# Five token tiles of 300, 494, 494, 494 and 282 columns in place of four of 412 and one of 416

**Profiler page.** One profiled execution on the slowest core, in us unless ns is written; L12 is line 12 of the kernel. 1 busy time (PEld: TensorE's weight loads), 2 busy tenths in 40 slices (PEclk: granted clock), 3 DMA queues, 4 the chain that ended last, 5 costly groups with the idle time before them and its releaser, 6 DMA issues.

```text
span 2358.0 us, 33647 instructions; the slowest of 8 cores (2354.9 to 2358.0 us)
## 1 busy us (share of the span) xinstructions
PE 2328.2 (99%) x14183; PEld 1293.5 (55%) x14183; DVE 938.2 (40%) x1613; ACT 577.5 (24%) x1027; POOL 447.4 (19%) x448
## 2 busy tenths in 40 slices
PE   7999999999999999999999999999999999999997
PEld 3555555555445555555555555555555555555554
DVE  3342332463687242332453323225655634223226
ACT  4301001342575101001331010114322420110124
POOL 2300000430674000000430000005200610000015
PEclk9999999999999999999999999999999999999999
DMA  9343323257302232323243233221424144224214
GB/s 201 48 51 36 45 28 43 30 73 171 69 2 37 32 49 36 45 29 44 27 50 39 32 45 42 36 36 19 56 37 41 17 57 51 28 37 51 34 25 144
DMA packets 189239, 116.45 MB, mean 49 GB/s; under 512 B 12320, under 2 KB 186560, under 8 KB 189088
## 3 DMA queue, kind: packets, MB, share of 16 engines
q0 software_dynamic: 170048, 90.66, 30.6%
q1 hardware_dynamic: 18496, 22.78, 3.5%
q10 hardware_dynamic: 544, 0.85, 0.1%
HBM read 183.29 MB, written 14.88 MB: 84 GB/s over the span
## 4 chain that ended last, share of the span: by engine, by line
PE 94%; DMA 3%; DVE 2%; ACT 1%; POOL 1%; issue 0%; SPq 0%; DVEq 0%; POOLq 0%; ACTq 0%
PE ps L801 91%; DMA arena<-xT 2%; PE ps L889 2%; DVE arena L1119 1%; DVE arena L1134 0%; DMA arena<-vb 0%; PE ps L908 0%; DMA vb<-arena 0%; ACT arena L986 0%; ACT arena L996 0%; ACT L996 0%; POOL arena L1294 0%; ACT ps L1000 0%; POOL arena L1285 0%; POOL arena L1321 0%
## 5 line engine op out<-in xcount | busy, mean ns | idle before, releaser
L801 PE MATMUL ps<-arena 128*128 128x412 bf16 (+1 forms) x12850 | 2244.9, 337 | 6.8 <-DVE arena L1119 2.5
L801 PEld LDWEIGHTS ps<-arena 128*128 128x128 bf16 x12850 | 1253.4, 98 | 998.2 <-issue 6.5
L1126 DVE TENSOR_TENSOR arena<-arena,ps 128x412 bf16<-128x412 f32 (+1 forms) x440 | 256.4, 584 | 925.5 <-ACT arena L1015 925.4
L1015 ACT ACTIVATE arena<-ps 128x412 f32<-128x412 f32 (+1 forms) x440 | 226.3, 515 | 1342.5 <-PE ps L801 1340.1
L1134 DVE SCALAR_TENSOR_TENSOR arena<-ps,arena 128x412 f32<-128x412 f32 (+1 forms) x480 | 280.4, 586 | 243.4 <-PE ps L801 243.1
L1321 POOL TENSOR_TENSOR arena<-arena 128x412 f32<-128x412 f32 (+3 forms) x222 | 236.5, 1065 | 184.8 <-ACT arena L986 170.6
L1119 DVE SCALAR_TENSOR_TENSOR arena<-arena,ps 128x412 bf16<-128x412 f32 (+3 forms) x280 | 169.8, 635 | 80.0 <-ACT ps L1000 80.0
L986 ACT ACTIVATE arena<-arena 128x412 f32<-128x412 f32 (+1 forms) x254 | 135.5, 546 | 182.9 <-DVE arena L1134 118.2
L1285 POOL DMA_DIRECT2D arena<-ffn_w_gate x43 | 38.0, 885 | 635.7 <-PE ps L801 635.7
L1285 POOL DMA_DIRECT2D arena<-ffn_w_down x48 | 41.1, 862 | 589.5 <-PE ps L801 589.5
L1285 POOL DMA_DIRECT2D arena<-ffn_w_up x43 | 38.1, 886 | 187.2 <-PE ps L801 187.2
(11 more groups left out here) (68 smaller groups left out, 422.8 us busy)
## 6 DMA issues: line engine op xcount, KB each, us to landing
arena<-ffn_w_gate POOLq DMA_DIRECT2D x43, 512.0 KB, 8.3
arena<-ffn_w_up POOLq DMA_DIRECT2D x43, 512.0 KB, 10.1
arena<-ffn_w_down POOLq DMA_DIRECT2D x32, 512.0 KB, 9.3
yT<-arena SPq DMA_DIRECT2D x16, 412.0 KB, 4.4
arena<-ffn_w_down POOLq DMA_DIRECT2D x16, 384.0 KB, 7.7
arena<-a_w_pw POOLq DMA_DIRECT2D x12, 512.0 KB, 13.2
arena<-b_w_in POOLq DMA_DIRECT2D x12, 512.0 KB, 9.0
vb<-arena SPq DMA_DIRECT2D x8, 512.0 KB, 5.0
```

What stands on the lines that cost most here:

```text
L801: mm = e.matmul(psum[:, b, 0:w], lhs, rhs, start=(k == 0), stop=(k == len(terms) - 1))
L1015: e.activation(out=ST[:, s, 0:w], in_=psum[:, bg, 0:w], func=AF.Silu)._wait_ge(*must(produced.at(f, j, ti))).then_inc(*silued.up(f, j, ti))
L1126: e.tensor_tensor(out=HB[:, jj, t0:t0 + w], in0=ST[:, s, 0:w], in1=psum[:, bu, 0:w], op=ALU.mult)._wait_ge(*must(silued.at(f, j, ti))).the ...
```

**Starting point.**

| what | value |
|---|---|
| time, median of 3 runs | 2360.26 us |
| fastest run | 2359.09 us |
| time of the profiled execution | 2360.03 us |
| span of the profiled core | 2358.0 us (cores: 2354.9 to 2358.0) |
| TensorE busy | 2328.2 us (99%) |
| TensorE weight loads | 1293.5 us (55%) |
| VectorE busy | 938.2 us (40%) |
| ScalarE busy | 577.5 us (24%) |
| GpSimd busy | 447.4 us (19%) |
| HBM read / written | 183.29 / 14.88 MB |

**Reference program.**

```python
def swiglu(x, w_gate, w_up, w_down):
    return (jax.nn.silu(x @ w_gate) * (x @ w_up)) @ w_down

def conformer_conv_mixer(x, buf, w_pw1, b_pw1, w_dw, b_dw, ln_g, ln_b, w_pw2, b_pw2):
    h = x @ w_pw1 + b_pw1
    a, g = jnp.split(h, 2, axis=-1)
    v = a * jax.nn.sigmoid(g)
    c, new_buf = causal_dwconv(v, buf, w_dw)
    c = jax.nn.silu(layer_norm(c + b_dw, ln_g, ln_b))
    return c @ w_pw2 + b_pw2, new_buf

def short_gated_conv_mixer(x, buf, w_in, w_conv, w_out):
    bch = x @ w_in
    b_gate, c_gate, h = jnp.split(bch, 3, axis=-1)
    c, new_buf = causal_dwconv(c_gate * h, buf, w_conv)
    return (b_gate * c) @ w_out, new_buf
...
    for i in range(DEPTH):
        x = x + 0.5 * swiglu(rms_norm(x, ffn1_norm[i]), ...)
        x = x + mixer(rms_norm(x, mix_norm[i]))
        x = x + 0.5 * swiglu(rms_norm(x, ffn2_norm[i]), ...)
    return rms_norm(x, final_norm), ...
```

**Patch.** One constant changes, and with it every width and offset that the program takes from it. The last tile has 266 prompt columns and the 16 sample columns. The numbers of matmuls, norms and gates stay as they were, and the sum of the widths is 2064 in both. The convolution's own 512 column phases do not follow `TILES`. The `warm` matmuls have the width of the first tile.

```diff
-TILES = [(0, 412), (412, 412), (824, 412), (1236, 412), (1648, 416)]
+TILES = [(0, 300), (300, 494), (794, 494), (1288, 494), (1782, 282)]
 NT = len(TILES)
 LASTP = SEQ - TILES[-1][0]
 PW2_NEEDS = [(0,), (1,), (2,), (3,), (3, 4)]
```

**Outcome.** Run time stayed within half a per cent, up by 0.49%.

| what | before | after |
|---|---|---|
| time, median | 2359.68 us (4 runs) | 2371.14 us (4 runs, 2370.34 to 2372.43) |
| ratio, 95% interval | | 1.0049 [1.0036, 1.0062] |
| spans of the cores | 2354.9 to 2358.0 us | 2363.4 to 2370.4 us |
| TensorE busy on the slowest core | 2328.2 us | 2334.0 us |

The account below looks back on a forecast made before the run. The prediction took TensorE as the bound, busy 2328.2 of 2358.0 us. Steady stages 0, start +2, end +1 and other seams +1 gave 2360 + 4 = 2364 us, range 2354 to 2376.

Parts of the forecast that it names:

- The steady stages cost the same, no fixed cost per matmul appears: Steady stages: same matmul count and column sum, weight loads still hidden by narrow matmuls, so extra cost put at 0.
- The start costs 2 us, through the fourth tile's later input, which holds up ScalarE: Start: fourth tile ends 134 columns later in the input, about 2.5 us; ScalarE blocks gates behind it: about +2 us.
- set this off against the earlier arrival and called it 0: Start: first tile arrives about 1 us sooner, but narrower matmuls give about 1.1 us less work before weights land: about 0.
- The end costs 1 us: End: last tile leaves about 3.5 us less matmul time to cover the fourth tile's norm on VectorE: about +1 us.
- the gain expected from smaller applies and stores at the very end: End: the last tile's own updates, applies and store shrink, counted within the end's net of about +1 us.
- The other seams cost 1 us in all: Other stage ends: the norm sums there move forward as at the kernel's end, about +1 us in all.

**Why the prediction was right, and where its sum was wrong.**

The forecast was 2364 us, 4 us more than before, within 2354 to 2376 us. The time is 2371.14 us, 11.5 us more: the direction and the range held, and the sum was too small by two thirds. The range held because it was wide, not because the sum had found the costs: the largest one that was traced to its cause is not in it.

**The main cause.** The change moves no work; it shortens the time that TensorE spends on the first and on the last tile, and in four places something that used to be hidden under it no longer is. With the first tile alone at 300 (300, 470, 470, 412 and 412) the start took 2.35 us more and the matmul stages behind it nothing; with the last tile alone at 282 (446, 446, 446, 444 and 282) the pointwise stage of mixer A took 3.70 us more and the last stage 2.03. With the change itself, as the mean of the cores, 10.87 us were lost: 3.78 in the pointwise stage, 3.08 at the start, 2.14 in the last stage, 0.95 in the first weight group of the second FFN, 0.91 behind the last matmul; the other stages sum to 0. The largest loss that was traced to its cause is a wait for one store (the sample convolution's new state, from its single buffer) in the pointwise stage: 2.69 us, shown twice. With two buffers for the stored state the stage fell from 115.73 to 113.04 us, and with the two weight loads held behind that store, and one buffer, it fell to 113.04 us as well. Not all of it may be won: the convolution behind it then took 0.96 and 0.56 us more, as TensorE waited there for input instead (0.51 us more as well in a kernel with the same stall, so part of that can be the run). A last tile of 282 lets TensorE release the weight loads 0.94 us ahead of the store instead of 0.29, so that both loads are issued before it and not only the first; the store then holds VectorE for 6.32 us from its issue instead of 3.24 (2.75 with the loads held back), VectorE is late in emptying PSUM, and TensorE stands. The Trainium skill (DMA: Bandwidth & Descriptors, "Queues, rings and completion order") says that a DMA engine takes turns, packet by packet, between the queues that have work; by that, loads in flight on GpSimd's queue slow a store on SyncE's, and the traces agree. That the order of the issues matters so much is not stated there; the runs show it.

**The steady stages cost the same, no fixed cost per matmul appears.** Right. 8175 matmuls with the same sum of columns took 1426.54 us before and 1426.81 after. A fixed 2.5 ns is there at 282, 300, 412, 416 and 494 columns, and the weight loads stay hidden at 282.

**The start costs 2 us, through the fourth tile's later input, which holds up ScalarE.** The size was near, the mechanism was wrong. The start lost 3.08 us, and 2.35 us with tiles of 300, 470, 470, 412 and 412, where the matmul stages behind it took what they took before. All six kernels with a first tile of 300 took 154.4 to 156.8 us to the second weight group, the two with 412 and 446 took 152.8 and 153.5. But ScalarE's wait for that input fell from 5.9 to 3.3 us on the profiled cores. What grew was TensorE's wait for the squares of the tiles still landing, from 8.7 to 10.4 us on these cores and from 8.2 to 11.9 us as the mean of the eight (10.8 us in that other kernel). A first tile of 300 leaves less work to do while the next one comes; I had set this off against the earlier arrival and called it 0. With fillers of 412 columns instead of 300 the start took 156.79 us, where kernels with the change's start took 154.43 to 156.74, so work to fill the time is not what is missing there, or by less than that spread. The granted clock was at its lower level for 2.1 us of the first 60 before and 6.8 us after (mean of the cores); that cannot be the whole of it, since with tiles of 300, 441, 441, 441 and 441 it was 2.1 us as before and the start still took 2.45 us more. How much of the 3.08 us is due to it was not separated.

**The end costs 1 us.** Mis-sized: with the stores the end lost 3.05 us. The last stage lost 2.14 us, and 2.03 with the last tile alone at 282. The timelines of TensorE show the two waits on GpSimd's sums, first of the kernel before, then of the kernel after:

```profile
2338.68 5.97 PE L801 MATMUL ps<-arena 128*128 128x412 bf16 x33 [0.21 <-POOL arena L1321]
2346.42 0.35 PE L801 MATMUL ps<-arena 128*128 128x416 bf16 x1 [1.76 <-POOL arena L1321]
```

```profile
2351.18 4.22 PE L801 MATMUL ps<-arena 128*128 128x494 bf16 x33 [1.69 <-POOL arena L1321]
2357.54 0.29 PE L801 MATMUL ps<-arena 128*128 128x282 bf16 x1 [2.14 <-POOL arena L1321]
```

The first wait, for the sums of the fourth tile's norm, is the one that a short last tile uncovers: 1.69 us instead of 0.21. That the gain expected from smaller applies and stores at the very end came is not seen: 11.62 us from the last matmul to the end instead of 10.72, and with other widths 12.15 to 17.09 us in the kernels tried later. What sets the landing of those stores stays open.

**The other seams cost 1 us in all.** Mis-sized by half: about 2 us. The second FFN lost 0.95 us and the second chunk of the pointwise stage 1.09 us (what is left there without the store's wait, 113.04 less 111.95). By the traces VectorE is late in both, with a norm's applies or with the gating that stands behind them: on the profiled cores TensorE waits 0.8 us for an apply in the first and 0.95 us for a gating in the second. That is argued from the order of the instructions; no run took it away. They came with the change's widths alone: neither 300 first with 470 behind it nor 282 last with 446 ahead of it brought them. Which width of the five they take was not tried.

**What was missing.** The sum looked at TensorE, VectorE and the input, and not at what SyncE's and GpSimd's queues do when TensorE releases them earlier. 2.69 us of the pointwise stage come from that, of a mean loss of 10.87, more than any term of the sum, and on the slowest core of the profiled execution 7.4 us were lost in that stage, as TensorE's clock fell to 0.50 for 6 us right behind the stall.

**What to carry to other kernels.**

When tiles are made uneven and the sum of work stays, price each place where a tile's time covers something else: the narrow one covers less, and it also lets the loads behind it go earlier. Look for a wait with a small margin on a transfer (here a store that held VectorE for 3.2 us from its issue, while TensorE still had PSUM banks to fill), and ask which other transfer now gets ahead of it. A second buffer, or one wait that holds a load which is in no hurry, takes such a wait away; neither brings back the time of a start that is short of data.

**What had not been expected of the hardware.**

- An odd width costs, and an odd first column costs more: matmuls of 441 columns took 0.83 ns more each than their columns and the fixed 2.5 ns account for (5.45 us over 6540), 0.4 to 0.5 ns where the tile begins at an even column and 1.2 ns where it begins at an odd one. 412, 416, 494, 300 and 282 fit that sum within 0.1 ns, 446 and 444 within 0.3 ns.
- A small store on one queue took twice as long from its issue (6.32 us instead of 3.24) because two loads on another queue were issued some 0.6 us earlier relative to it, both ahead of it instead of one; with both held behind it, it took 2.75 us.
- A stall of TensorE in the middle of the kernel (2.54 us of work in 5 us) was followed by 6 us at the lower clock: 13 matmuls, in 5.04 us of work, where 36 fit.
